# Latents of keys and queries and the output projection's operand turned by transposing DMAs, in a fused hybrid decoder layer

## The chip, the cores and the metric

The kernel runs on the 8 cores of one Trainium2 chip. The batch has 8 sequences; each core computes one whole sequence of 4096 rows, and no core needs anything of another. The time is the device time of the slowest core, in microseconds. A run is one execution of the program on all 8 cores.

Each core has TensorE (PE in the profile: matmuls, and transposes, which are matmuls with an identity matrix), VectorE (DVE), ScalarE (ACT), GpSimd (POOL) and SyncE (SP), which here only issues DMAs; sixteen DMA engines move the data. PSUM, where TensorE writes, has 8 banks of 128 x 512 f32.

## The reference

One decoder layer on x (4096 x 1024 for a core), cut to its steps:

```python
h = rmsnorm(x, pre_norm_mix) * (1 + sc1) + sh1        # sc, sh, g: from silu(c) @ w_ada + b_ada
cq, ckv, kpe, rq, rk, rv, rg = split(h @ w_in)        # 384, 256, 32, 256, 256, 512, 512 columns
# group 1: attention with compressed keys and queries, 8 heads, causal
q = rmsnorm(cq) @ w_q_b        # per head 64 + 32, the 32 turned by position (rope)
kv = rmsnorm(ckv) @ w_kv_b     # per head 64 of key, 64 of value; 32 more of key from rope(kpe)
y1 = rmsnorm(softmax(mask(q @ k.T * 96**-0.5)) @ v)   # 4096 x 512
# group 2: retention, 4 heads, chunks of 128 rows: decayed scores inside a chunk and a carried state
y2 = silu(rg) * groupnorm(retention(rope(rq), rope(rk), rv))   # 4096 x 512
x = x + g1 * rmsnorm(concat(y1, y2) @ w_out)          # output projection, 1024 x 1024
h = rmsnorm(x, pre_norm_ffn) * (1 + sc2) + sh2
x = x + g2 * rmsnorm((silu(h @ w_gate) * (h @ w_up)) @ w_down) # feed-forward, 2816 wide
```

A matmul on TensorE sums over the partitions. So rmsnorm(cq), rmsnorm(ckv) and concat(y1, y2), which are computed with rows on the partitions, must be turned (columns on the partitions) before the matmuls with w_q_b, w_kv_b and w_out.

## The kernel before

The 4096 rows are 8 blocks of 512 (s, sb or t in the code) and 32 tiles of 128 (tb). A plan in Python, `make_plan`, writes one list of named steps, and each engine's program goes through the list and emits its part of each step. The steps that matter here:

- X, N, NP, NS, T: load, norm and turn a tile of x. Z0 to Z4: the input projection's five column groups, Z0 the query latents (384), Z1 the key latents (256) and kpe (32). Z0 and Z1 leave the normed latents of a block in `cqn` and `ckn`, four tiles each. RT, RA, RB, RS, RG, RM, RO: retention of a tile, whose result (f32, 128 x 512) goes to DRAM (`yg_scr`).
- L0, L1, L2: TensorE turns the block's four `ckn` tiles (8 transposes of 128 x 128 into one PSUM bank), the first two thirds of `cqn` (8), and its last third (4) with kpe. ScalarE copies the first two banks out to `ckT` and `cqT`; VectorE copies the third. LO stores kpe's part for the keys of all heads and, if need be, parks `ckT` or `cqT` in DRAM. V and K (values, keys of a block) read `ckT`; QA, QB, QN (queries) read `cqT`. Both are one buffer each: for blocks whose V and K or queries come later (keys of 5 and 6, queries of 6 and 7), LO parks them and CL or CQ reload them.
- S, E, PV: attention. A unit is 128 keys of a head against the block's 512 queries. Up to block 4 an item is one unit, and its exponential on ScalarE (line 1153) writes PS; from block 5 an item is two units, its exponential is 128 x 1024 and writes PT. S is the item's scores on TensorE, PV its values, two items later. HE ends a head, OS and OT end a block's norm; YS stores the block's attention result `Y0` to DRAM (`ym_scr`).
- The output projection, per tile: YL loads a block's attention result into `Y1` (for block 7 it is taken from `Y0` itself), OL loads the retention result into `yg0` or `yg1`; OY on VectorE scales it to bf16 into `ygb`, a single buffer; O1 is eight transposes into one bank, four from Y0 or Y1 and four from `ygb`, and VectorE's copy of the bank to one of two `yT`; O2 is the product with w_out in two halves of 8 matmuls (128 x 512 each); OK reloads x; OQ, OR, OM, OA, OX norm, add and store.
- WL and WO load and fold w_out in 16 pieces through two buffers `wof`: SyncE issues a load when GpSimd has freed its buffer.
- P2T and P2X turn rows for the feed-forward (P2X by DMA transposes); GU is a gate and up step (16 matmuls of 128 x 512), D a down step.

Attention of a block runs beside a *fill*, a list of other steps, which `attend` spreads over the block's items by the costs in `COST`. Fills: attention of blocks 0 to 4 runs beside the projections of blocks 1 to 7 and their keys and queries, that of block 5 beside w_out's loading and the output projection of blocks 0 and 1, that of 6 beside that of 2 and 3, that of 7 beside that of 4 to 6. The output projection of block 7 (tiles 28 to 31) runs between the first gate steps.

The list is not the last word: the tables `MOVED` (one for each engine but SyncE's too) hold a number of places by which the n-th step of a kind is moved on that engine (`turns`). So each engine has an order of its own, and semaphores keep the data right. An engine works through its order strictly: SyncE too, where a DMA whose source is not ready holds every later issue.

A matmul or transpose is recorded on line 883 or 886, a DMA of SyncE on line 1890 or, for a transposing one, on the line that issues it.

## Time and profile before

| | |
|---|---|
| time, median of 3 runs | 1965.95 us (1962.86 to 1969.9) |
| profiled execution | 1963.4 us; its slowest core, core 5, spans 1961.8 us |
| spans of cores 0 to 7 | 1951.0, 1959.3, 1947.3, 1956.3, 1959.5, 1961.8, 1952.8, 1944.3 us |
| TensorE busy | 1837.9 us, 94% of the span, 13520 instructions |
| ScalarE busy | 906.4 us, 46% |
| VectorE busy | 869.1 us, 44% |
| GpSimd busy | 539.0 us, 27% |

All rows below are of core 5. Times in a timeline count from the start of its span. "Busy" of TensorE includes short stops inside a run of matmuls, so a busy TensorE is not one at its peak. The granted clock is the share of its full speed (2.4 GHz) at which TensorE was let run; 0.50 is 1.2 GHz.

### The profile page before, as it was taken

What the parts mean: (1) busy time and instruction counts of PE and PEld (TensorE: products, weight loads), DVE (VectorE), ACT (ScalarE), POOL (GpSimd) and SP (SyncE); (2) the same over time, 40 slices, a digit from 0 to 9 for tenths busy, and PEclk for the clock granted to TensorE, in tenths of its full rate; (3) what the DMA queues carried; (4) which work ended last, traced back from release to release, by engine and by line L of the source; (5) the groups of instructions that cost most, each with busy time, mean ns of one, the idle gap of its engine ahead of it and who ended that gap; (6) DMA issues with size and microseconds to landing.
All of it is one profiled execution on the core that took longest, in us unless ns stands there. A gap on an engine that the chain in (4) does not pass through costs nothing.

```text
span 1961.8 us, 40963 instructions; the slowest of 8 cores (1944.3 to 1961.8 us)
## 1 busy us (share of the span) xinstructions
PE 1837.9 (94%) x13520; PEld 968.4 (49%) x13520; DVE 869.1 (44%) x1942; ACT 906.4 (46%) x1496; POOL 539.0 (27%) x875
## 2 busy tenths in 40 slices
PE   1779889999999899999999999999999999999998
PEld 1344555556565455565554444444444444444443
DVE  4477666786655656555456232122222212122121
ACT  2536477677777688888881221121212212121111
POOL 3264443433423233334333130201102020110202
PEclk9889999999999899999999999999999999999999
DMA  9876543231111633645889650131303112130202
GB/s 213 197 161 144 132 108 91 68 80 53 51 55 50 176 114 129 172 136 159 190 184 175 126 172 0 65 86 39 112 1 123 28 70 81 44 108 1 87 1 75
DMA packets 120113, 199.01 MB, mean 101 GB/s; under 512 B 38248, under 2 KB 69608, under 8 KB 119912
## 3 DMA queue, kind: packets, MB, share of 16 engines
q1 hardware_dynamic: 89384, 163.05, 26.7%
q0 software_dynamic: 30528, 33.36, 11.7%
q8 instruction: 117, 1.92, 0.4%
q14 instruction: 84, 0.69, 0.1%
HBM read 167.67 MB, written 50.53 MB: 111 GB/s over the span
## 4 chain that ended last, share of the span: by engine, by line
PE 84%; DMA 5%; ACT 3%; issue 2%; DVE 2%; SPq 1%; POOL 1%; another core or an unknown queue 0%; POOLq 0%; ACTq 0%; DVEq 0%
PE bank L883 83%; DMA W<-w 2%; PE bank L886 2%; ACT PT L1153 2%; SPq L1890 1%; ACT PS L1153 1%; DMA wof<-wout 1%; DMA cqT<-cqT_scr 1%; DMA xt<-x 1%; DVE rs L1340 0%; DVE KT L1351 0%; POOL qp L1695 0%; DMA kpT_scr<-kpT 0%; POOL lst L1695 0%
## 5 line engine op out<-in xcount | busy, mean ns | idle before, releaser
L883 PE MATMUL bank<-Q,KT 96*128 96x512 bf16 (+3 forms) x1152 | 355.3, 362 | 23.9 <-ACT PS L1153 15.7
L1153 ACT ACTIVATE PT<-bank 128x1024 bf16<-128x1024 f32 x318 | 309.4, 1022 | 59.3 <-PE bank L883 57.8
L1153 ACT ACTIVATE sgt<-bank 128x512 bf16<-128x512 f32 x176 | 105.2, 598 | 469.7 <-PE bank L883 469.7
L883 PE MATMUL bank<-Wd,h1T 128*128 128x512 bf16 x1408 | 305.2, 379 | 0.0
L1340 DVE TENSOR_TENSOR h1T<-bank,sgt 128x512 bf16<-128x512 f32 x176 | 121.6, 691 | 398.8 <-PE bank L883 394.3
L883 PE MATMUL bank<-W,hT 128*128 128x512 bf16 (+2 forms) x1280 | 274.9, 355 | 24.3 <-DMA W<-w 8.1
L1153 ACT ACTIVATE PS<-bank 128x512 bf16<-128x512 f32 x420 | 236.0, 599 | 83.7 <-PE bank L883 81.9
L883 PE MATMUL bank<-h2Ta,KT 128*128 128x512 bf16 x1024 | 222.6, 379 | 0.0
L883 PE MATMUL bank<-h2Tb,KT 128*128 128x512 bf16 x1024 | 221.7, 379 | 0.0
L883 PEld LDWEIGHTS bank<-Wd,h1T 128*128 128x128 bf16 x1408 | 137.7, 98 | 166.2
L883 PEld LDWEIGHTS bank<-W,hT 128*128 128x128 bf16 x1280 | 114.2, 99 | 110.9 <-issue 31.0
L1348 DVE SCALAR_TENSOR_TENSOR tt<-bank,dst,G2b 128x512 f32<-128x512 f32 x64 | 45.1, 746 | 268.7 <-POOL dst L1695 268.7
L1153 ACT ACTIVATE junk<-bank 128x512 bf16<-128x512 f32 x64 | 38.2, 597 | 269.0 <-PE bank L883 269.0
L1695 POOL TENSOR_TENSOR dst<-dst 128x1 f32<-128x1 f32 x32 | 6.2, 193 | 562.8 <-ACT junk L1153 562.8
L883 PEld LDWEIGHTS bank<-h2Tb,KT 128*128 128x128 bf16 x1024 | 100.2, 98 | 120.8
L883 PEld LDWEIGHTS bank<-h2Ta,KT 128*128 128x128 bf16 x1024 | 100.0, 98 | 119.9
L883 PEld LDWEIGHTS bank<-V,PT 128*128 128x128 bf16 x2544 | 118.1, 97 | 68.5 <-issue 1.1
L883 PEld LDWEIGHTS bank<-Q,KT 96*128 96x128 bf16 x1152 | 100.8, 98 | 98.3 <-issue 43.2
L883 PE MATMUL bank<-V,PT 128*128 128x65 bf16 x2544 | 128.7, 193 | 0.0
L883 PE MATMUL bank<-Wo,yT 128*128 128x512 bf16 x512 | 128.6, 379 | 0.1
L883 PEld LDWEIGHTS bank<-V,PS 128*128 128x128 bf16 x1680 | 100.1, 97 | 52.4 <-issue 2.3
L883 PE MATMUL bank<-V,PS 128*128 128x65 bf16 x1680 | 119.2, 193 | 0.6 <-ACT PS L1153 0.5
(190 smaller groups left out, 2240.7 us busy)
## 6 DMA issues: line engine op xcount, KB each, us to landing
xr<-x_scr SPq DMA_DIRECT2D x64, 512.0 KB, 3.9
ox<-x SPq DMA_DIRECT2D x32, 512.0 KB, 4.1
x_scr<-ox SPq DMA_DIRECT2D x32, 512.0 KB, 3.9
...
yg_scr<-yn SPq DMA_DIRECT2D x32, 256.0 KB, 2.1
...
yg<-yg_scr SPq DMA_DIRECT2D x32, 256.0 KB, 3.8
```

What stands on the lines that cost most here:

```text
L883: return pe.matmul(out, lhsT=l, rhs=r, start=first, stop=final, **kw)
L886: return pe.transpose(out=out, in_=src, identity=K.identb)
L1153: return act.activation(out=out, in_=src, func=func, **kw)
L1340: return dve.tensor_tensor(out=out, in0=p, in1=q, op=op)
L1348: return dve.scalar_tensor_tensor(out=out, in0=p, scalar=s, in1=q, op0=op0, op1=op1)
L1695: return pool.tensor_tensor(out=out, in0=p, in1=q, op=op)
L1890: return sp.dma_start(out=out, in_=src).then_inc(K.sem(sem), 16)
```

## The change

For blocks 2 to 7 (`TURNED = 2`) L0 and L1 are gone. In their place SyncE issues CK, four transposing DMAs (128 x 256 each) from `ckn` to `ckT`, and CT, four (128 x 384 each) from `cqn` to `cqT`. L2 turns only kpe there. For all 32 tiles O1 and YL are gone. SyncE issues YA, one transposing DMA (128 x 512) from `ym_scr` in DRAM, or `Y0` for block 7, to the first half of a `yT`, and YB, one from `ygb` to the second half. There are four `yT` where `Y1` stood; `ygb` stays single, and OY of a tile waits until the transposing DMAs of the tile before have landed. O2 waits for both halves of its `yT`. V, K and the queries wait for CK and CT, the next block's Z0 and Z1 too, which overwrite `cqn` and `ckn`. The tables MOVED are new for all engines.

```diff
-        "L0": (0, -6, -2, -8, 0, 0, -8, -27),
...
+        "L0": (0, -6),
...
@@ -440,7 +442,7 @@
 
 
 def latents(sb):
-    return [("L0", sb), ("L1", sb), ("L2", sb), ("LO", sb)]
+    return ([("CK", sb), ("CT", sb), ("L2", sb)] if sb >= TURNED else [("L0", sb), ("L1", sb), ("L2", sb)]) + [("LO", sb)]
 
 
 def keys(t):
@@ -453,15 +455,12 @@
 
 def outproj(first, last):
 
-    out = ([("YL", first)] if first < NB - 1 else []) + [("OL", first * 4), ("OL", first * 4 + 1), ("OY", first * 4), ("O1", first * 4)]
+    out = [("OL", first * 4), ("OL", first * 4 + 1), ("YA", first * 4), ("YA", first * 4 + 1), ("OY", first * 4), ("YB", first * 4)]
     for tb in range(first * 4, last * 4 + 4):
         more = tb < last * 4 + 3
-        s = (tb + 1) // 4
-        turn = more and tb % 4 == 3
-        out += [("OK", tb)] + ([("YL", s)] if turn and s < NB - 1 else []) + [("O2", tb, 0)]
-        out += [("OL", tb + 2)] if tb + 2 < last * 4 + 4 else []
-        out += [("OY", tb + 1)] if more else []
-        out += [("O2", tb, 1)] + ([("O1", tb + 1)] if more else [])
+        out += [("OK", tb)] + ([("YA", tb + 2), ("OL", tb + 2)] if tb + 2 < last * 4 + 4 else []) + [("O2", tb, 0)]
+        out += [("OY", tb + 1), ("YB", tb + 1)] if more else []
+        out += [("O2", tb, 1)]
         out += [("OQ", tb), ("OR", tb), ("OM", tb), ("OA", tb), ("OX", tb)]
     return out
...
-        self.yT = [t(f"yT{i}", 1024, BF16, o + 20480 + 2048 * i) for i in range(2)]
+        self.yT = [t(f"yT{i}", 1024, BF16, (o + 20480 + 2048 * i) if i < 2 else 133120 + 2048 * (i - 2)) for i in range(4)]
...
+
+    def keys_turned(self, t):
+
+        return (self.sem("ck_turned"), 64 * (t - TURNED + 1)) if t >= TURNED else self.gone("L0", t)
+
+    def queries_turned(self, s):
+        return (self.sem("cq_turned"), 64 * (s - TURNED + 1)) if s >= TURNED else self.gone("L1", s)
...
-            for j in range(4):
-                tr(pb[:, j * 128:(j + 1) * 128], K.cqn[j][:, 256:384])
+            if sb < TURNED:
+                for j in range(4):
+                    tr(pb[:, j * 128:(j + 1) * 128], K.cqn[j][:, 256:384])
...
                 if K.kdirect(t):
-                    pe.wait_ge(*K.gone("L0", t))
+                    pe.wait_ge(*K.keys_turned(t))
...
-                    pe.wait_ge(*K.gone("L1", s))
-                    pe.wait_ge(*K.gone("L2", s))
+                    pe.wait_ge(*K.queries_turned(s))
+                    if s < TURNED:
+                        pe.wait_ge(*K.gone("L2", s))
                 else:
                     pe.wait_ge(K.sem("cq_in"), 16 * P.at["CQ", (s,)])
...
-        elif kind == "O1":
-            tb = a[0]
...
-            pe.wait_ge(*K.got("yb", tb))
-            for c in range(4):
-                tr(pb[:, c * 128:(c + 1) * 128], ym[:, j * 512 + c * 128:j * 512 + (c + 1) * 128])
-            for c in range(4):
-                x = tr(pb[:, (4 + c) * 128:(5 + c) * 128], K.ygb[:, c * 128:(c + 1) * 128])
-            x.then_inc(*K.tell_full(*name))
         elif kind == "O2":
             tb, hf = a
             if hf == 0 and not rest:
-                pe.wait_ge(*K.gone("O1", tb))
+                pe.wait_ge(K.sem(f"yT_in{tb % 4}"), 32 * (tb // 4 + 1))
                 if tb == 0:
...
+                    act.wait_ge(*K.queries_turned(tb // 4 - 1))
...
             if tb:
-                dve.wait_ge(*K.full("O1", tb - 1))
+                dve.wait_ge(K.sem(f"yT_in{(tb - 1) % 4}"), 32 * ((tb - 1) // 4 + 1))
             ts(K.ygb, K.yg[tb % 2], K.sv[tb // 4][:, tb % 4:tb % 4 + 1], ALU.mult).then_inc(K.sem("yb"), 1)
-        elif kind == "O1":
-            tb = a[0]
-            dve.wait_ge(*K.full(*name))
-            if tb >= 2:
-                dve.wait_ge(*K.full("O2", tb - 2, 1))
-            cp(K.yT[tb % 2], pb).then_inc(*K.tell_gone(*name))
...
+        elif kind == "CK":
+            sb = a[0]
+            sp.wait_ge(*K.gone("Z1", sb * 4 + 3))
+            if K.kparked(sb):
+                sp.wait_ge(K.sem("ck_out"), 16 * K.kparked(sb))
+            if P.lasttenant[name] is not None:
+                sp.wait_ge(*K.gone("K", P.lasttenant[name], 3))
+            for j in range(4):
+                sp.dma_start_transpose(out=K.ckT.rearrange("p (c n) -> p c n", c=2)[:, :, j * 128:(j + 1) * 128],
+                                       in_=K.ckn[j]).then_inc(K.sem("ck_turned"), 16)
+        elif kind == "CT":
+            sb = a[0]
+            sp.wait_ge(*K.gone("Z0", sb * 4 + 3))
+            sp.wait_ge(K.sem("cq_out"), 16 * K.qparked(sb)) if not K.qdirect(sb - 1) else sp.wait_ge(*K.gone("QN", sb - 1, 3))
+            for j in range(4):
+                sp.dma_start_transpose(out=K.cqT.rearrange("p (c n) -> p c n", c=3)[:, :, j * 128:(j + 1) * 128],
+                                       in_=K.cqn[j]).then_inc(K.sem("cq_turned"), 16)
...
             if not K.kdirect(sb):
-                sp.wait_ge(*K.gone("L0", sb))
+                sp.wait_ge(*K.keys_turned(sb))
                 go(dr["ckT"][sb], K.ckT, "ck_out")
             if not K.qdirect(sb):
-                sp.wait_ge(*K.gone("L1", sb))
+                sp.wait_ge(*K.queries_turned(sb))
                 go(dr["cqT"][sb], K.cqT, "cq_out")
...
-        elif kind == "YL":
-            s = a[0]
-            if s < NB - 1:
...
-                go(K.y1, dr["ym"][s], "ym_in")
+        elif kind == "YA":
+            tb = a[0]
+            b, j = tb // 4, tb % 4
+            if tb < 2:
+                sp.wait_ge(*K.got("xn", 31))
+            elif tb < 4:
+                sp.wait_ge(K.sem("yg_out0"), 256)
+                sp.wait_ge(K.sem("yg_out1"), 256)
...
+            if b < NB - 1:
+                sp.wait_ge(K.sem("ym_out"), 16 * (b + 1))
...
+                rows = K.y0[:, j * 512:(j + 1) * 512]
+            sp.dma_start_transpose(out=K.yT[tb % 4][:, 0:512].rearrange("p (c n) -> p c n", c=4), in_=rows).then_inc(K.sem(f"yT_in{tb % 4}"), 16)
+        elif kind == "YB":
+            tb = a[0]
+            sp.wait_ge(*K.got("yb", tb))
+            if tb < 2:
+                sp.wait_ge(*K.got("xn", 31))
+            elif tb < 4:
+                sp.wait_ge(K.sem("yg_out0"), 256)
+                sp.wait_ge(K.sem("yg_out1"), 256)
+            else:
+                sp.wait_ge(*K.full("O2", tb - 4, 1))
+            sp.dma_start_transpose(out=K.yT[tb % 4][:, 512:1024].rearrange("p (c n) -> p c n", c=4), in_=K.ygb).then_inc(K.sem(f"yT_in{tb % 4}"), 16)
```

The tables' effect at three places. In the rows, `bank` is a PSUM bank and the numbers behind names are the program's buffer numbers.

SyncE, at the seam after the last projected tile (`yn1` is the last retention result; `wof` are w_out's pieces; `cqT` is stored by LO 7 and reloaded by CQ 6; `G1b` is the first gate vector's load). Before:

```order
L1890 DMA wof0_176<-wout 128x512
L1890 DMA kpT_scr<-kpT_119 32x512
L1890 DMA cqT_scr<-cqT_115 128x1536
L1890 DMA yg_scr<-yn1_111 128x512
L1890 DMA G1b_185<-g1_scr 128x1024
L1890 DMA wof1_177<-wout 128x512
L1890 DMA KT_43<-kpT_scr 32x8x512 x2
L1890 DMA wof0_176<-wout 128x512
L1890 DMA cqT_115<-cqT_scr 128x1536
```

Now:

```order
L1884 DMA wof0_175<-wout 128x512
L1884 DMA kpT_scr<-kpT_118 32x512
L1884 DMA cqT_scr<-cqT_114 128x1536
L1884 DMA wof1_176<-wout 128x512
L1884 DMA KT_43<-kpT_scr 32x8x512 x2
L1884 DMA wof0_175<-wout 128x512
L1884 DMA cqT_114<-cqT_scr 128x1536
L1884 DMA yg_scr<-yn1_110 128x512
L1884 DMA G1b_186<-g1_scr 128x1024
```

Ahead of the store of `cqT` stand nine loads of w_out's pieces where eleven stood, the five before CK 7 among them; the yg store and `G1b`, which stood between it and the reload of `cqT`, are behind the reload now.

TensorE, around the first matmuls of block 6's queries (QA 6, `bank3<-cqT,Wq`), at the start of block 5's attention (`Q,KT` scores, `V,PS` values of block 4's last items). Before:

```order
L883 MATMUL bank0<-Q0_88,KT_43 128x512
L883 MATMUL bank1<-V_44,PS3_93 128x65 x4
L883 MATMUL bank1<-V_44,PS4_94 128x65 x4
L883 MATMUL bank1<-V_44,PS5_95 128x65 x4
L883 MATMUL bank0<-Q1_89,KT_43 128x512
L883 MATMUL bank0<-trib_61,identb_60 128x128
L883 MATMUL bank0<-Q1_89,KT_43 128x384
L883 MATMUL bank0<-trib_61,identb_60 128x128
L883 MATMUL bank0<-Q1_89,KT_43 128x128
L883 MATMUL bank0<-trib_61,identb_60 128x128
L883 MATMUL bank1<-Q1_89,KT_43 128x512 x2
L883 MATMUL bank3<-cqT_115,Wq_112 128x512 x3
```

Now:

```order
L888 MATMUL bank0<-Q0_88,KT_43 128x512
L888 MATMUL bank1<-V_44,PS4_94 128x65 x4
L888 MATMUL bank0<-Q0_88,KT_43 128x512
L888 MATMUL bank1<-V_44,PS5_95 128x65 x4
L888 MATMUL bank3<-cqT_114,Wq_111 128x512 x3
L888 MATMUL bank0<-Q0_88,KT_43 128x512
L888 MATMUL bank1<-V_44,PS0_90 128x65 x4
L888 MATMUL bank0<-Q0_88,KT_43 128x512
```

QA 6 has moved up from behind the last value matmuls and first two-unit scores to between items of block 4, six score steps further up.

TensorE, at the turn into the feed-forward (`h2Ta,KT` x16 is one gate and up step, `Wo,yT` x8 a half of O2, `identb` the transposes of O1). Before:

```order
L883 MATMUL bank<-h2Ta,KT 128x512 x16
L886 MATMUL bank<-identb,Y_101 128x128 x4
L886 MATMUL bank<-identb,ygb 128x128 x4
L883 MATMUL bank<-h2Ta,KT 128x512 x16
L883 MATMUL bank<-Wo,yT_178 128x512 x16
L886 MATMUL bank<-identb,Y_101 128x128 x4
L886 MATMUL bank<-identb,ygb 128x128 x4
L883 MATMUL bank<-h2Ta,KT 128x512 x16
L883 MATMUL bank<-Wo,yT_179 128x512 x16
```

Now:

```order
L888 MATMUL bank<-h2Ta,KT 128x512 x32
L888 MATMUL bank<-Wo,yT_177 128x512 x16
L888 MATMUL bank<-Wo,yT_178 128x512 x8
L888 MATMUL bank<-h2Ta,KT 128x512 x16
L888 MATMUL bank<-Wo,yT_178 128x512 x8
L888 MATMUL bank<-h2Ta,KT 128x512 x16
L888 MATMUL bank<-Wo,yT_179 128x512 x8
L888 MATMUL bank<-h2Ta,KT 128x512 x16
L888 MATMUL bank<-Wo,yT_179 128x512 x8
```

The transposes are gone, the two halves of tile 28 stand together, and the first half of tile 29 follows them without a gate step between.

## Rows read from the trace of the kernel before

**Rows 1.** Busy time by stage: us, TensorE busy (matmuls), granted clock, DMA share, GB/s.

```profile
235.00:640.00 405.00, 386.80 (x3810) 1.00 0.27 72
640.00:675.00 35.00, 25.81 (x242) 0.85 0.75 207
675.00:1032.00 357.00, 349.81 (x3982) 1.00 0.57 152
1032.00:1072.00 40.00, 39.98 (x212) 1.00 1.02 181
```

**Rows 2.** Transposes of line 886: count, ns min/median/max, first and last start, shape.

```profile
L886 PE MATMUL bank<-identb,cqn x72: 216/219/220, 242.6 to 635.9; 128*128 128x128 bf16 x72
L886 PE MATMUL bank<-identb,ckn x48: 216/219/222, 241.6 to 633.6; 128*128 128x128 bf16 x48
L886 PE MATMUL bank<-identb,Y x128: 216/219/220, 685.1 to 1068.1; 128*128 128x128 bf16 x128
```

**Rows 3.** TensorE's timeline, block 7's latents: start us, us, engine line, operation.

```profile
633.17 0.61 PE L886 MATMUL bank<-identb,ckn 128*128 128x128 bf16 x8
633.62 0.38 PE L883 MATMUL bank<-Q,KT 96*128 96x512 bf16 x1
```

**Rows 4.** TensorE's timeline around one O1.

```profile
744.86 0.60 PE L883 MATMUL bank<-Q,KT 96*128 96x512 bf16 x2
745.53 0.60 PE L883 MATMUL bank<-Q,KT 96*128 96x512 bf16 x2
746.21 0.39 PE L886 MATMUL bank<-identb,Y 128*128 128x128 bf16 x4
746.43 0.39 PE L886 MATMUL bank<-identb,ygb 128*128 128x128 bf16 x4
746.77 0.59 PE L883 MATMUL bank<-Q,KT 96*128 96x512 bf16 x2
...
747.69 0.59 PE L883 MATMUL bank<-Q,KT 96*128 96x512 bf16 x2
```

**Rows 5.** ScalarE's timeline over the same stretch.

```profile
745.61 3.85 ACT L1153 ACTIVATE PT<-bank 128x1024 bf16<-128x1024 f32 x4 [0.40 <-PE bank L883]
```

**Rows 6.** Tile cqT: ScalarE's copies out of PSUM.

```profile
L1153 ACT ACTIVATE cqT<-bank x8: 1019/1032/1072, 117.3 to 636.1; 128x1024 bf16<-128x1024 bf16 x8
```

**Rows 7.** Tile h2Tb: SyncE's issues of transposing DMAs, and their landing.

```profile
L2098 SPq DMA_TRANSPOSE h2Tb<-xn2b x16: 1217/1221/1700, 1108.2 to 1754.8; - x16
...
DMA to landing us min/median/max: 3.0/3.1/5.9
```

**Rows 8.** Busy times in three us that hold one such transfer.

```profile
1638.00:1641.00 3.00, 3.00 (x16) 1.34 (x15) 1.45 (x2) 1.18 (x3) 0.74 (x2) 1.00 0.45 87
```

**Rows 9.** TensorE's timeline at the seam, with idle time and its releaser.

```profile
662.06 1.44 PE L883 MATMUL bank<-cqT,Wq 128*128 128x512 bf16 x3 [5.83 <-DMA cqT<-cqT_scr]
```

**Rows 10.** Busy times and granted clock just after the wait.

```profile
660.00:664.00 4.00, 1.94 (x5) 0.73 (x6) 0.26 (x1) 0.00 (x0) 1.90 (x3) 0.50 1.00 282
```

**Rows 11.** SyncE's issues at the seam.

```profile
642.27 0.37 SPq L1890 DMA_DIRECT2D cqT_scr<-cqT  x1
...
643.31 1.55 SPq L1890 DMA_DIRECT2D G1b<-g_scr  x1
...
647.51 2.67 SPq L1890 DMA_DIRECT2D cqT<-cqT_scr  x1
```

**Rows 12.** TensorE's timeline at the turn into the feed-forward.

```profile
1031.92 7.07 PE L883 MATMUL bank<-h2Ta,pre 128*128 128x512 bf16 x32
...
1046.17 3.62 PE L883 MATMUL bank<-Wo,yT 128*128 128x512 bf16 x16
```

**Rows 13.** VectorE's timeline: ygb of tile 28.

```profile
1039.70 0.47 DVE L1344 TENSOR_SCALAR ygb<-yg,sv 128x512 bf16<-128x512 f32 x1
```

**Rows 14.** DMA issues of 1023 to 1070 us: count, KB each, us to landing.

```profile
yg<-yg_scr SPq DMA_DIRECT2D x2, 256.0 KB, 8.8
```

More of the change, by code:

```diff
@@ L34 @@
 LOOK = 2
+TURNED = 2
 def bcast(v, dims):
@@ L1209, in scalar_program @@
             if tb >= 4 and tb % 4 == 0:
[L1210 to L1211 removed]
+                if tb <= 4 * TURNED:
+                    act.wait_ge(*K.full("L1", tb // 4 - 1))
+                    act.wait_ge(*K.full("L2", tb // 4 - 1))
+                else:
+                    act.wait_ge(*K.queries_turned(tb // 4 - 1))
             if tb >= 2:
@@ L1218, in scalar_program @@
             if tb >= 4 and tb % 4 == 0:
-                act.wait_ge(*K.full("L0", tb // 4 - 1))
+                if tb <= 4 * TURNED:
+                    act.wait_ge(*K.full("L0", tb // 4 - 1))
+                else:
+                    act.wait_ge(*K.keys_turned(tb // 4 - 1))
             if tb >= 2:
@@ L1519, in vector_program @@
                 dve.wait_ge(K.sem("kp_out"), 16 * sb)
-                dve.wait_ge(K.sem("cq_out"), 16 * K.qparked(sb)) if not K.qdirect(sb - 1) else dve.wait_ge(*K.gone("QN", sb - 1, 3))
-            cp(K.cqT[:, 1024:1536], pb[:, 0:512])
+                if sb < TURNED:
+                    dve.wait_ge(*K.gone("QN", sb - 1, 3))
+            if sb < TURNED:
+                cp(K.cqT[:, 1024:1536], pb[:, 0:512])
             cp(K.kpT[0:32, :], pb[0:32, 512:1024]).then_inc(*K.tell_gone(*name))
@@ L2058, in sync_program @@
                 sp.wait_ge(*K.got("yn", 31))
-                sp.wait_ge(*K.full("L1", 7))
+                sp.wait_ge(*K.keys_turned(7))
+                sp.wait_ge(*K.queries_turned(7))
                 sp.wait_ge(*K.full("L2", 7))
@@ L2094, in sync_program @@
             if sb == 1:
-                sp.wait_ge(*K.full("O1", 31))
+                sp.wait_ge(*K.full("O2", 31, 1))
             else:
```

33 lines of the change are left out of this document (12 added, 21 removed), and 271 rows, old and new, of the table MOVED.

## The prediction, written before the changed kernel ran

> **What bounds the kernel now.** The page's busy times come first: TensorE stands far above the others. Then the busy times by stage [rows 1]. From 235 to 640 us (blocks 2 to 7 are projected while attention of blocks 0 to 4 runs) TensorE is busy 386.8 of 405 us; from 675 to 1032 us (attention of blocks 5 to 7 with the output projection between) 349.8 of 357; the seam 640 to 675 is the exception, 25.8 of 35, at a granted clock of 0.85. Everything the change touches lies in 235 to 1072 us. The rest, the opening and some 890 us of feed-forward, stays.
>
> "Busy" flatters TensorE in 675 to 1032: it contains short waits that no idle time shows. The timeline of 745 to 750 us [rows 4] has them. Two score matmuls and eight value matmuls, one item, take 745.53 - 744.86 = 0.67 us. Four transposes take 746.43 - 746.21 = 0.22 us. So after the eight of them TensorE is free at 746.65, yet the next scores start at 746.77, and the ones after that at 747.69 where 746.77 + 0.67 = 747.44 would do: 0.12 + 0.25 = 0.37 us lost, while ScalarE runs four exponentials back to back, 3.85 us, 0.96 each [rows 5]. TensorE and ScalarE take turns as the limit within one 128-row tile of the output projection.
>
> **Removed: TensorE's transposes.** Between 200 and 700 us there are 72 of cqn and 48 of ckn [rows 2], all of blocks 2 to 7. O1 is 128 of Y [rows 2] and as many of ygb, 256. Each occupies the stream for 0.055 us: eight of ckn from 633.17 to 633.62 [rows 3], four in 0.22 us [rows 4]. The 0.219 us of a row [rows 2] is its latency; they overlap. Sum: 120 x 0.055 = 6.6 us, 256 x 0.055 = 14.1 us, 20.7 in all. The page "TensorE: Matmul & The Clock Gate" of the Trainium skill, Part 4, gives about 275 ns for a transpose in a kernel; by that 376 would give back 103 us. Our rows have a fifth of it, because they run in a stream, and I go by the rows.
>
> What comes back of it. Latents, 6.6 us: TensorE is 95% busy there; I take 5.5. O1 of tiles 0 to 27, 28 x 0.44 = 12.3 us: none, if ScalarE is the limit around each; 12.3 + 28 x 0.37 = 22.7 if the waits just counted go too, which the new order may bring, for in it a half of O2 stands every two items. ScalarE's floor in this stage is 318 exponentials x 0.96 = 305 us, TensorE's 318 x 0.67 + 28 x 3.45 + 12.3 = 322 and by my estimate some 17 for queries, keys and the first gate step, against 357 there: neither is at its floor. I take 11. O1 of tiles 28 to 31, 4 x 0.44 = 1.8 us, comes back whole, since TensorE is busy all of 1032 to 1072 [rows 1].
>
> ScalarE loses its copies of cqT and ckT, about 1.03 us each [rows 6], twelve: 12.4 us of its work in a stage where it is seldom the limit. I take 1 us, between 0 and the 18 us that TensorE idles there. VectorE's yT copies hide behind TensorE: 0.
>
> **Added: 112 transposing DMAs.** The nearest row is the feed-forward's, 128 x 1024: SyncE issues one in 1.22 us, it lands 3.1 us after the issue begins [rows 7], and one filled the sixteen DMA engines for 0.45 x 3 = 1.35 us [rows 8]. A quarter to a half of that size should issue in 0.3 to 0.6 us and land in about 3; here a 128-row tile adds two halves, again 1.35 us of the engines per 10 us, where they are 57% used [rows 1]. Output tiles have four yT buffers, and SyncE asks for a tile's halves two to three tiles (over 20 us) ahead: hidden, cost 0, and 28 x (landing + 1.2 - 10) if a landing exceeds 9 us.
>
> Latents: V of a block now waits for CK, which SyncE issues behind other work. Four issues and a landing are at most 4 x 0.6 + 3.1 = 5.5 us. For block 2 the new order puts seven more score steps ahead of V. For block 7 it doesn't: CK 7 stands behind five loads of w_out that each wait for GpSimd, V 7 comes three score steps after L2. I charge +1 us; 0 to 6.
>
> **The seam.** QA 6 waited 5.83 us for cqT's reload [rows 9] and then ran at a granted clock of 0.50 [rows 10], its three matmuls taking 1.44 us; some 1.7 us go there: 7.5 us with the wait. Its chain on SyncE: store of cqT at 642.27, G1b at 643.31, reload issued at 647.51 [rows 11], landed by 662. The new order stores cqT two w_out loads earlier and puts the reload ahead of G1b, but wants it earlier as well: QA 6 stands six score steps further up. If the landing stays as it is, these six wait behind it, +4.5 us; if it is as short as 3 us, the stall goes, -7.5. I take the reload 3 us earlier at issue and 2 us shorter without G1b ahead: -4.
>
> **The turn into the feed-forward.** Here is the new wait. ygb is one buffer; OY of tile t+1 on VectorE now waits until YB of tile t has *landed*, where O1 freed it in 0.4 us. Behind OY 29 on VectorE stand the evictions of gate steps, and TensorE needs them. Count from 1031.92, when TensorE starts gate step 2 [rows 12]. Gate step and 16 matmuls of O2 cost 3.45 each (1031.92 to 1046.17 is four of them and 0.44). ygb of tile 28 is ready at 1039.70 + 0.47 [rows 13], at 8.3. With a landing L, yT of 28 is there at 8.3 + L; TensorE wants it at 4 x 3.45 = 13.8. Tile 29 is there 0.6 + L later, wanted 3.45 later, as O2 of 28 and of 29 now follow directly. L = 3.1: no stall. The loads of yg in that stretch took 8.8 us [rows 14], four 1 MB weight loads beside them and the engines full, 1.02 of their time [rows 1]: L = 8.8 gives 3.3 + 5.9 = 9.2 us. YB moves half of yg's bytes; with L = 6 it is 0.5 + 3.2 = 3.7. I take +3.7.
>
> **Sum:** -5.5 - 11 - 1.8 - 1 + 1 - 4 + 3.7 = -18.6 us. The profiled execution took 1963.4 us (span 1961.8 and 1.6 around it), 2.5 under the median 1965.95 of the runs. Against the median: 1947.
>
> **Rivals.**
> A, the waits go too: 6.6 + 22.7 + 1.8 + 7.5 = 38.6 less the 3.7, -35: 1931. For it: the O2 halves spread evenly. Against: ScalarE's floor is close, and fewer TensorE matmuls per item make more items ScalarE's.
> B, ScalarE is the limit in blocks 5 to 7: the 11 shrink to 3: -10.6, 1955. For it: the waits of rows 4. Against: the floors above.
> C, slower: the single ygb at the turn under full DMA engines. At L = 15 the four tiles stall 9.5, 12.2, 5.3 and 1.8 us, 29 in all, against 22.3 gained elsewhere: +6.5, 1972. It decides from about L = 13. For it: engines at 1.02 of their time. Against: 8.8 us for twice the bytes.
> D, the DMA's transposes are serial at a price per 128 x 128 block. If one took 1.31 us, a tile's eight would take 10.5 us, the present pace of a tile (9 x 0.67 + 3.45 + 0.44 + 0.37 = 10.3): blocks 5 to 7 give nothing, the turn costs 5.7 with L = 7: -5.5 - 1.8 - 1 + 1 - 4 + 5.7 = -5.6, and late tiles some 2 more, 1962. Against: eight blocks landed 3.1 us after issue. This is what "VectorE: DVE Perf Modes" of the Trainium skill, The three transpose paths, would give with its 1309 ns for the DMA and 390 for TensorE; its rules name TensorE for 128 x 128 where PSUM will do. The trace disagrees with it as a rate.
>
> **How the numbers follow.** Forecast 0.60 (1938 to 1957), A 0.14, B 0.11, C 0.10, D 0.05. The range takes the forecast, B, and A to its upper half: 1930 to 1966, leaving out C and the lower half of A. Faster or slower counts from 0.3%, 5.9 us, about what a measurement tells: faster below 1960. The forecast's, A's and nearly all of B give 0.80; same 0.09 (D, tails); slower 0.11 (C, tail).
>
> **What would show it.** Right: TensorE's count falls by 376; no wait on yT before tile 28; the stretch of blocks 5 to 7 is 9 to 14 us shorter; L of YB near 6 us at the turn and a wait of 2 to 5 us before O2 of tile 29; QA 6 waits under 4 us. Wrong: waits of TensorE for cqT or ckT of more than 3 us in blocks 2 to 5, DMA transposes of 128 x 512 that take much over 0.7 us of the engines, or ScalarE's share in 675 to 1032 rising to near 1.

## The result, and where the time went

The changed kernel takes 2019.6 us, median of 6 runs (the kernel before beside it 1969.6): a ratio of 1.0254, 95% interval 1.0230 to 1.0279. One of the six, 2207.9 us, ran with a lower granted clock on the cores of one die and is left out of the ratio. The forecast was 1947, its range ended at 1966. The kernel is slower by 50 us where 19 were to be gained.

The page of the changed kernel (its slowest core is core 3, that of the kernel before was core 5): its head, its busy times and its packets, and under them the packets of the kernel before:

```profile
span 2019.4 us, 40215 instructions; the slowest of 8 cores (1995.2 to 2019.4 us)
PE 1838.6 (91%) x13144; PEld 956.5 (47%) x13144; DVE 850.5 (42%) x1904; ACT 900.2 (45%) x1484; POOL 536.9 (27%) x875
DMA packets 170815, 207.64 MB, mean 103 GB/s; under 512 B 89848, under 2 KB 121208, under 8 KB 170616
```

```profile
DMA packets 120113, 199.01 MB, mean 101 GB/s; under 512 B 38248, under 2 KB 69608, under 8 KB 119912
```

TensorE has 13144 matmuls, 376 fewer, as the change says, and yet 1838.6 us of busy time where it had 1837.9. The 376 blocks of 128 x 128 that DMAs now turn bring 51,600 packets of under 512 bytes (89,848 against 38,248), some 137 a block. The busy times by stage, over the stretches of [rows 1] and with its columns:

```profile
235.00:640.00 405.00, 372.38 (x3512) 0.97 0.32 77
675.00:1032.00 357.00, 329.09 (x3584) 0.99 0.69 166
1032.00:1072.00 40.00, 36.75 (x368) 0.96 0.71 137
```

From 235 to 640 us TensorE is busy 372.4 us instead of 386.8, from 675 to 1032 us 329.1 instead of 349.8, and the granted clock, 1.00 there before, is below it. Fewer matmuls, more idle time: it waits. Since the same work now comes later, stretches are better cut by the work than by time. Attention has 738 exponentials on ScalarE, in the same order in both kernels; the start of the n-th, in us, is a milestone:

| exponential | before | after | later by | within the stretch |
|---|---|---|---|---|
| 1st | 181.8 | 184.1 | 2.3 | 2.3 |
| 101st | 357.7 | 374.9 | 17.3 | +15.0 (latents of blocks 2 and 3) |
| 301st | 559.6 | 577.6 | 18.0 | +0.7 |
| 401st | 640.4 | 665.9 | 25.6 | +7.6 (latents of blocks 6 and 7) |
| 521st | 780.2 | 802.1 | 21.9 | -3.7 (QA 6) |
| 541st | 803.6 | 832.9 | 29.3 | +7.4 (tiles 9 and 10) |
| 738th | 1029.3 | 1061.4 | 32.1 | +2.8 |
| end of the span | 1961.8 | 2019.4 | 57.6 | +25.5 (the turn) |

The table compares core 5 with core 3. In the mean of the eight cores the same stretches change by +14.6, -0.2, +5.8, -1.5, +6.7, +2.2 and, at the turn, +23.5 us, so the loss isn't one core's. Four stretches hold it. In TensorE's timeline (start, duration, line, operation, in brackets the idle time before it and what ended it) the stops in them, and that of QA 6, are these:

```profile
256.76 2.72 PE L888 MATMUL bank<-Wv,ckT 128*128 128x512 bf16 x6 [8.03 <-DMA ckT<-ckn]
...
334.61 1.01 PE L888 MATMUL bank<-Wv,ckT 128*128 128x512 bf16 x2 [3.94 <-DMA ckT<-ckn]
...
578.37 0.38 PE L888 MATMUL bank<-Q,KT 96*128 96x512 bf16 x1 [3.78 <-ACT PS L1145]
...
662.19 1.01 PE L888 MATMUL bank<-Wv,ckT 128*128 128x512 bf16 x2 [3.38 <-DMA ckT<-ckn]
...
680.79 1.44 PE L888 MATMUL bank<-cqT,Wq 128*128 128x512 bf16 x3 [4.00 <-DMA cqT<-cqT_scr]
...
825.21 1.87 PE L888 MATMUL bank<-Wo,yT 128*128 128x512 bf16 x4 [3.89 <-DVE mo L1349]
...
1103.23 3.15 PE L888 MATMUL bank<-Wo,yT 128*128 128x512 bf16 x7 [23.74 <-DMA yT<-ygb]
```

Block 2's V waits 8.03 us for ckT, block 3's 3.94, block 7's 3.38. At 578 the releaser is ScalarE, but ScalarE stood behind its next Z0, which waited 6.38 us for the transposing DMAs that read `cqn`, as the row below has it. QA 6 waits 4.00 us (5.83 before, [rows 9]). At 825 O2 of tile 10 waits for VectorE's eviction of the tile before (`mo`), and VectorE stands at OY 13, which may not overwrite the single `ygb` before YB 12 has landed; that landing took 13.7 us. At the turn 23.74 us. The rows behind the stops at 578 and at 825:

```profile
576.79 0.49 ACT L1145 ACTIVATE cqn<-bank 128x384 bf16<-128x384 f32 x1 [6.38 <-DMA cqT<-cqn]
...
823.86 0.49 DVE L1342 TENSOR_SCALAR ygb<-yg,sv 128x512 bf16<-128x512 f32 x1 [3.44 <-DMA yT<-ygb]
```

After the longest stops TensorE runs at about half clock for a while, 0.53 and 0.50 in the two stretches below, and its matmuls take longer. That adds busy time where transposes were taken away; that it is the whole of the difference isn't shown.

```profile
256.00:262.00 6.00, 5.24 (x14) 1.93 (x15) 1.38 (x2) 2.39 (x4) 0.00 (x0) 0.53 0.45 134
1103.00:1107.00 4.00, 3.77 (x9) 1.31 (x10) 1.11 (x3) 0.00 (x0) 0.00 (x0) 0.50 0.33 79
```

**The DMAs themselves.** The transposing DMAs by line: the issue's duration on SyncE as minimum, median and maximum in ns. Under them, from the same views, the time to landing of CK's and of YB's.

```profile
L1956 SPq DMA_TRANSPOSE ckT<-ckn x24: 1156/1215/2216, 243.8 to 659.7; - x24
L1963 SPq DMA_TRANSPOSE cqT<-cqn x24: 1165/1227/2493, 237.6 to 633.4; - x24
L2037 SPq DMA_TRANSPOSE yT<-ym_scr x28: 1173/1214/2233, 554.8 to 984.5; - x28
L2037 SPq DMA_TRANSPOSE yT<-Y x4: 1261/3716/6270, 1067.2 to 1077.0; - x4
L2048 SPq DMA_TRANSPOSE yT<-ygb x32: 1173/1175/5581, 701.3 to 1117.2; - x32
...
DMA to landing us min/median/max: 2.3/2.3/8.8
DMA to landing us min/median/max: 2.4/3.0/20.1
```

128 x 256, 128 x 384 and 128 x 512 all take SyncE 1.2 us to issue in the median, as 128 x 1024 does in [rows 7]. Four CT and four CK of a block are 10 us of SyncE's queue. A landing of these two is 2.3 us at best and 20.1 at worst. ("Advanced Engine Details and Errata" of the Trainium skill, X-Bar Transpose (TRN2), says that transpose DMAs on TRN2 are as fast as regular ones. For a landing at its best the trace agrees: 2.3 us for 64 KB and 2.4 for 128 KB turned, 2.5 for a plain load of `yg` (256 KB) in the same kernel. For the issue it doesn't: a plain one takes 0.33 us, as the next rows show.) At the turn both stretch. SyncE there:

```profile
1065.76 0.33 SPq L1884 DMA_DIRECT2D G2b<-g_scr  x1
1067.24 15.55 SPq L2037 DMA_TRANSPOSE yT<-Y  x4
1082.94 5.58 SPq L2048 DMA_TRANSPOSE yT<-ygb  x1
```

and the DMA issues of 1060 to 1105 us (count, KB each, us to landing):

```profile
Wd<-wd POOLq DMA_DIRECT2D x4, 1024.0 KB, 26.8
yT<-Y SPq DMA_TRANSPOSE x4, 20.4
```

VectorE's row for that tile's `ygb`:

```profile
1073.30 0.48 DVE L1342 TENSOR_SCALAR ygb<-yg,sv 128x512 bf16<-128x512 f32 x1
```

A plain load (G2b, 512 KB) is issued in 0.33 us; the plain load of `yg` behind YB 28 takes 2.18, so plain issues stretch here too. The four YA take 15.55 together (1.3, 1.6, 6.3 and 5.8), and YB of tile 28, whose `ygb` was there at 1073.8, is issued only at 1082.94, takes 5.58 to issue and lands after 20.1, at 1103.0. Four 1 MB loads of w_down are on their way at the same time. So TensorE's wait is 9 us of queue and 20 of issue and landing, less what TensorE had to do meanwhile.

### The profile page after: what moved, and what is told of

The parts are those of the page before. It is cut to its first block, busy times and chain, and to the rows that moved or that the text cites. A ratio compares the mean times of both kernels' runs of the same rounds, so it can differ in the third digit from the quotient of the medians.

```text
span 2019.4 us, 40215 instructions; the slowest of 8 cores (1995.2 to 2019.4 us)
## 1 busy us (share of the span) xinstructions
PE 1838.6 (91%) x13144; PEld 956.5 (47%) x13144; DVE 850.5 (42%) x1904; ACT 900.2 (45%) x1484; POOL 536.9 (27%) x875
## 2 busy tenths in 40 slices
DMA packets 170815, 207.64 MB, mean 103 GB/s; under 512 B 89848, under 2 KB 121208, under 8 KB 170616
## 4 chain that ended last, share of the span: by engine, by line
PE 76%; DMA 8%; SPq 5%; ACT 4%; issue 3%; DVE 2%; POOL 2%; another core or an unknown queue 0%; POOLq 0%; ACTq 0%; DVEq 0%
PE bank L888 75%; SPq L1884 3%; DMA yT<-ygb 2%; ACT PT L1145 2%; DMA waf<-w_ada 2%; SPq L2037 1%; PE bank L891 1%; DMA xt<-x 1%; SPq L1963 1%; SPq L1956 1%; DMA cqT<-cqT_scr 1%; ACT PS L1145 1%; DMA bb<-b_ada 1%; DVE rs L1338 0%; DMA ckT<-ckn 0%
## 5 line engine op out<-in xcount | busy, mean ns | idle before, releaser
L888 PE MATMUL bank<-Q,KT 96*128 96x512 bf16 (+3 forms) x1152 | 359.8, 366 | 37.2 <-ACT PS L1145 18.3
L1145 ACT ACTIVATE PT<-bank 128x1024 bf16<-128x1024 f32 x318 | 309.9, 1023 | 57.8 <-PE bank L888 56.6
L888 PE MATMUL bank<-W,hT 128*128 128x512 bf16 (+2 forms) x1280 | 279.4, 360 | 21.1 <-ACT cqn L1145 6.8
```

Of the source, the lines that this page charges most:

```text
L888: return pe.matmul(out, lhsT=l, rhs=r, start=first, stop=final, **kw)
L1145: return act.activation(out=out, in_=src, func=func, **kw)
```

## The experiments

All ratios are to the kernel before, run beside. In the runs that undo or do one part, every other instruction kept its PSUM bank and its place in its engine's order: the plan was built once as it was, then built again with each step's bank given and the edit applied.

**Is the removal worth anything?** `one_tr`, the kernel before with

```diff
 # O1 (and L0, L1 of blocks 2 to 7 in the same way)
-            for c in range(4):
-                tr(pb[:, c * 128:(c + 1) * 128], ym[:, j * 512 + c * 128:j * 512 + (c + 1) * 128])
-            for c in range(4):
-                x = tr(pb[:, (4 + c) * 128:(5 + c) * 128], K.ygb[:, c * 128:(c + 1) * 128])
+            x = tr(pb[:, 0:128], K.ygb[:, 0:128])
```

Expected:

> The kernel before, with one transpose instead of eight in each O1 (32) and in each L0 and L1 of blocks 2 to 7 (12), and copies that repeat the one block they find: 308 transposes fewer on TensorE, nothing added, the copies as long as before. It leaves out part of the turning, so that its time is only the worth of the removal. If TensorE's stream is the limit around them, as the prediction's sum has it: 308 x 0.055 = 17 us shorter, 12 to 17 with what idles anyway. If ScalarE is the limit in blocks 5 to 7: -4 for the latents, -1.5 for the last four tiles, near nothing else, some -6 us.

Measured 0.9991, interval 0.9975 to 1.0007: 308 transposes fewer are worth 1.8 us, between 5 gained and 1 lost. TensorE's timeline of this kernel at the place of [rows 4] shows why:

```profile
745.05 0.41 PE L883 MATMUL bank<-V,PT 128*128 128x65 bf16 x8
745.29 0.22 PE L886 MATMUL bank<-identb,ygb 128*128 128x128 bf16 x1
745.86 0.59 PE L883 MATMUL bank<-Q,KT 96*128 96x512 bf16 x2 [0.35 <-ACT PT L1152]
746.77 0.59 PE L883 MATMUL bank<-Q,KT 96*128 96x512 bf16 x2
```

One transpose stands where eight stood, and the next scores start 745.86 - 745.29 = 0.57 us after it, as they started 746.77 - 746.21 = 0.56 us after the first of eight. The time of O1 is now idle time, 0.35 us, ended by ScalarE's exponential. The same holds elsewhere: behind 21 of the 28 O1 of tiles 0 to 27 this kernel's next scores wait for ScalarE. From the 441st to the last exponential it takes 342.4 us, the kernel before 342.8. ScalarE need not be busy all the time to be the limit: it is in just those items in which O1 stood. The prediction's rival B had this for blocks 5 to 7 and still gave 3 us. Where no exponential stands beside them, transposes do give their time back: from the last exponential to the end, with the last four O1 in it, the mean of the eight cores falls from 932.8 to 931.5 us.

**Which part costs what?** `lat_only` (CK and CT only), `out27` (YA and YB of tiles 0 to 27 only), `turn_only` (YA and YB of tiles 28 to 31 only), each from the kernel before:

```diff
 # lat_only, on SyncE: what is issued ahead of which step
+ANCHOR = {("CS", 3): [("CT", 2)], ("RO", 10): [("CK", 2)], ("CS", 4): [("CT", 3), ("CK", 3)], ("CS", 5): [("CK", 4), ("CT", 4)],
+          ("CS", 6): [("CK", 5), ("CT", 5)], ("CS", 7): [("CK", 6)], ("LO", 6): [("CT", 6)], ("RO", 30): [("CT", 7)], ("WL", 7): [("CK", 7)]}
 # out27, on SyncE: a tile's two halves ahead of the retention load two tiles on
+            if n[0] == "OL" and 2 <= n[1] < 30:
+                out += [("YA", n[1] - 2), ("YB", n[1] - 2)]
 # turn_only, on SyncE behind G2L
+        order[i:i] = [("YA", 28), ("YA", 29), ("YA", 30), ("YA", 31), ("YB", 28), ("OL", 30), ("YB", 29), ("OL", 31), ("YB", 30), ("YB", 31)]
```

> Only the latents of blocks 2 to 7 are turned by DMAs (CK, CT); the output projection stays on TensorE, and every other instruction keeps the order and the PSUM bank that it had in the kernel before. Theory 1 (SyncE's queue: 1.2 us for each of eight issues per block, whatever the size, then the landing, and V and the next block's Z0 wait): 10 to 25 us slower than before, with waits of TensorE for ckT of 5 to 9 us at block 2 and more at others. Theory 2 (the loss of the full change is the turn and the new order alone): within 3 us of before.

> Only the output projection's operand of tiles 0 to 27 is turned by DMAs (YA and YB, a pair right before the load of tile t + 2 on SyncE); tiles 28 to 31 and all latents stay on TensorE, and every other instruction keeps the order and the PSUM bank that it had in the kernel before. The removal alone gave nothing measurable in these blocks, since O1 stood in time in which TensorE waits for ScalarE. So: within 4 us of the kernel before if the landings are hidden; +5 to +15 if SyncE's 56 issues of 1.2 us make loads or the halves late, with waits of TensorE for yT.

> The kernel before, in which only tiles 28 to 31 of the output projection, at the turn into the feed-forward, are turned by DMAs, issued in the changed kernel's order (four attention halves, then tile 28's retention half); all else keeps order and bank. Theory 1 (the four 1 MB loads of w_down fill the engines, issues and landings stretch): a wait of TensorE of 15 to 25 us before tile 28's O2 and the kernel 15 to 25 us slower than before. Theory 2 (the stall at the turn is a child of the changed kernel's new order): under 6 us slower.

Measured: lat_only 1.0106 (1.0084 to 1.0128), 21 us; out27 1.0055 (1.0036 to 1.0074), 11 us; turn_only 1.0139 (1.0103 to 1.0174), 27 us. Together 3.0%, where the whole change costs 2.5% (1.0230 to 1.0279); its new order may hide a part, which no run separates. The costliest wait of each in TensorE's timeline, lat_only, out27 and turn_only in turn:

```profile
254.16 1.01 PE L948 MATMUL bank<-Wv,ckT 128*128 128x512 bf16 x2 [14.16 <-DMA ckT<-ckn]
```

```profile
799.79 1.44 PE L947 MATMUL bank<-Wo,yT 128*128 128x512 bf16 x3 [7.53 <-DMA yT<-ygb]
```

```profile
1073.35 1.87 PE L935 MATMUL bank<-Wo,yT 128*128 128x512 bf16 x4 [24.09 <-DMA yT<-ygb]
```

lat_only wants V of block 2 right after the latents and waits 14.16 us; the change's own order had moved V behind more score steps and waits 8.03. In both, two 1 MB loads of w_ada are under way there, and the four CK of block 2 land after 5.3 to 11.8 us (6.2 to 8.8 in the changed kernel) where most later ones take 2.3. out27 came out above the 4 us that hidden landings would have given, and in one place only: 7.53 us before tile 9's O2, with two 1 MB loads of gate weights beside it. (The expectations below speak of tile 8 there; it is tile 9.) YB 9 was issued at 785.96, only 6.3 us before TensorE wanted it, behind 10 us of small loads for the queries on SyncE, and landed 13.7 us later. How much of the wait is the queue's and how much the loads' no run separates. SyncE's issue of YB 9, and the DMA issues of 780 to 801 us:

```profile
785.96 2.51 SPq L2122 DMA_TRANSPOSE yT<-ygb  x1
...
pre<-wu POOLq DMA_DIRECT2D x1, 1024.0 KB, 19.2
yT<-ym_scr SPq DMA_TRANSPOSE x2, 13.3
yT<-ygb SPq DMA_TRANSPOSE x2, 8.9
```

**Number of issues or number of blocks?** `merged`, the changed kernel with

```diff
-            for j in range(4):
-                sp.dma_start_transpose(out=K.ckT.rearrange("p (c n) -> p c n", c=2)[:, :, j * 128:(j + 1) * 128],
-                                       in_=K.ckn[j]).then_inc(K.sem("ck_turned"), 16)
+            sp.dma_start_transpose(out=K.ckT.rearrange("p (b n) -> p b n", b=8), in_=K.cknall).then_inc(K.sem("ck_turned"), 16)
```

and the same for `cqn`.

> The changed kernel, in which the four transposing DMAs of a block's key latents are one (128 x 1024, ckT then ordered by tile), and those of its query latents one (128 x 1536): two issues for each block where there are eight. Theory 1 (an issue holds SyncE 1.2 us whatever its size): each CK and CT takes SyncE 1.2 to 1.5 us instead of 5, TensorE's waits for ckT and those behind ScalarE's Z0 (8.0, 3.9, 3.8, 3.4 us in the changed kernel) fall to half or less, 10 to 15 us faster than the changed kernel. Theory 2 (what counts is the bytes or blocks of 128 x 128 that are turned, a serial rate): one issue then takes as long as four, no gain.

Measured 1.0206 (1.0186 to 1.0227), against 1.0254 (1.0230 to 1.0279) some 9 us better. SyncE's issues of all blocks, and under them those of block 2:

```profile
L1957 SPq DMA_TRANSPOSE ckT<-ckn x6: 1222/1399/3855, 237.3 to 636.7; - x6
L1962 SPq DMA_TRANSPOSE cqT<-cqn x6: 1362/1492/4941, 231.6 to 612.1; - x6
...
231.63 4.94 SPq L1962 DMA_TRANSPOSE cqT<-cqn  x1
237.33 3.85 SPq L1957 DMA_TRANSPOSE ckT<-ckn  x1
```

1.40 and 1.49 us in the median for four times the data; V 2 still waits 4.16 us: these two were issued beside the 1 MB loads of w_ada, took 4.94 and 3.85 and landed after 11.0 and 9.5. The gain is just under the 10 to 15 us that were expected; that SyncE's time goes by the number of issues is clear from the medians.

**What makes the turn?** `ygb2`, the changed kernel with two buffers `ygb`:

```diff
-                dve.wait_ge(K.sem(f"yT_in{(tb - 1) % 4}"), 32 * ((tb - 1) // 4 + 1))
-            ts(K.ygb, K.yg[tb % 2], ...
+                dve.wait_ge(K.sem(f"yT_in{(tb - 2) % 4}"), 32 * ((tb - 2) // 4 + 1))
+            ts(K.ygb[tb % 2], K.yg[tb % 2], ...
```

> The changed kernel with two buffers ygb instead of one, so that the retention half of a tile can be scaled while the half before is still being turned. Rival C of the prediction (the single ygb makes the stall at the turn): TensorE's wait of 24 us falls below 8, some 16 us faster than the changed kernel. The queue theory (tile 28's own halves are late, behind four slow issues): TensorE's first wait at the turn stays 18 to 24 us, the kernel gains 0 to 5 us.

```profile
1090.46 3.91 PE L888 MATMUL bank<-Wo,yT 128*128 128x512 bf16 x10 [22.37 <-DMA yT<-ygb]
```

22.37 us, and 1.0250 (1.0222 to 1.0279): the single buffer is not what makes the turn. It does cost something before: from the 521st to the 541st exponential, where OY 13 stood behind YB 12, the mean of the eight cores falls from 30.1 to 26.8 us (23.4 in the kernel before). `turn_order` issues YB 28 right behind YA 28, ahead of the other YA:

```diff
+        order[i:i] = [("YB", 28), ("YA", 29), ("OL", 30)]          # behind YA 28
+        order[i:i] = [("YA", 30)]                                  # behind YB 29; YA 31 behind YB 30
```

> The changed kernel, with one edit in SyncE's order at the turn into the feed-forward: the retention half of tile 28 is issued right behind its attention half, ahead of the other three tiles' attention halves, and these one tile later each. Theory 1 (SyncE's queue holds YB 28 behind four slow issues, 15.6 us): YB 28 is issued some 10 us earlier, TensorE's wait falls from 24 to 12 to 16 us, the kernel is 8 to 12 us faster than the changed one. Theory 2 (the engines are full, and the landing takes until the weight loads are through, whenever it is issued): the wait stays over 20 us.

```profile
1083.42 6.36 PE L942 MATMUL bank<-Wo,yT 128*128 128x512 bf16 x16 [8.16 <-DMA yT<-ygb]
1097.09 3.15 PE L942 MATMUL bank<-Wo,yT 128*128 128x512 bf16 x7 [7.31 <-DMA yT<-ygb]
```

The first wait falls to 8.16 us, and tile 29 then waits 7.31: 15.5 together, within the 12 to 16 us that were expected. The 8 to 12 us that the kernel was to gain were not there: the stretch from the last exponential to the end is only 4.4 us shorter (953.6 against 958.0), and the ratio, 1.0246 (1.0225 to 1.0266), can't be told from the changed kernel's. YB 28 and YB 29 still take 13.6 and 12.9 us to land. `late_wd` and `late_wd2` move the four loads of w_down on GpSimd:

```diff
 # engine "pool": FL d 0 to 3 taken out, and put
+        i = order.index(("FL", "g", 5))          # late_wd: ahead of the last gate weights
+        i = order.index(("OA", 28)) + 1          # late_wd2: behind tile 28's last step
```

> The changed kernel, with one edit in GpSimd's order: the four 1 MB loads of w_down that run during the turn are issued behind tile 30's last step on GpSimd, when the output projection is nearly done. Theory 1 (the transposing DMAs are slow there only because those loads fill the sixteen engines): issues go back to about 1.2 us each and landings to 3 to 5 us, TensorE's wait of 24 us falls under 6, the kernel is 18 to 25 us faster than the changed one, unless the first down step then waits for its weights. Theory 2 (transposes out of SBUF, or several in a row, are slow by themselves): the wait stays near 20 us.

> The changed kernel with the four loads of w_down issued on GpSimd right behind tile 28's last step there: after the last retention half was issued, and before the loads that the last gate steps need, which late_wd held up. If the loads are the whole cause at the turn: no wait of TensorE above 3 us from 1060 us to the end, and a last stretch (last exponential to the end) of 932 to 936 us where the changed kernel has 958; 20 to 26 us faster than the changed kernel. If the loads must run in that place, the waits for them come back later: 950 us as in late_wd.

SyncE in late_wd at the turn, and below it TensorE's first O2 there and what came instead:

```profile
1064.37 5.55 SPq L2087 DMA_TRANSPOSE yT<-Y  x4
1071.04 1.19 SPq L2098 DMA_TRANSPOSE yT<-ygb  x1
...
1076.45 1.89 PE L938 MATMUL bank<-Wo,yT 128*128 128x512 bf16 x8
...
1147.64 2.72 PE L938 MATMUL bank<-h2Ta,late 128*128 128x512 bf16 x6 [8.86 <-DMA late<-wg]
```

The same four YA take 5.55 us instead of 15.55 and YB 28 1.19 instead of 5.58; YB 28 lands after 2.9 us; TensorE doesn't wait for yT at all. Here the expectation on the total missed: the kernel stayed at 1.0250 (1.0226 to 1.0274), because the last gate weights, issued behind the w_down loads, then came 8.86 and 6.04 us late. late_wd2 puts them in the gap between: no wait over 3 us from 1060 us on, 932.7 us from the last exponential to the end as in the kernel before (932.5), and 1.0146 (1.0114 to 1.0179). So 1.1% of the 2.5% is this one collision, and it is the loads that make it. ("DMA: Bandwidth & Descriptors" of the Trainium skill, Queues, rings and completion order, says that a DMA engine takes turns between its queues packet by packet. The some 550 small packets of a 128 x 512 transpose (four blocks at 137) would then each wait for a larger packet of a load. That the loads are the cause is shown; that it is by such turns is argued only.)

**The seam.** `seam_before`, the kernel before with the reload of cqT (CQ 6) right behind its store (LO 7) on SyncE:

```diff
+        order.remove(("CQ", 6))
+        order.insert(order.index(("LO", 7)) + 1, ("CQ", 6))
```

> The kernel before, with one edit in SyncE's order: the reload of cqT for QA 6 stands right behind the store of cqT, ahead of the last retention store, G1b, the loads of w_out and the keys' loads. If the wait of TensorE for that reload (5.8 us on core 5, 0 to 5.4 on others) is worth its length on the slowest core: 3 to 6 us faster than before. If what now comes later (w_out, block 7's keys) takes its place, no change or up to 3 us slower.

0.9995 (0.9976 to 1.0015). The wait of 5.83 us is gone from TensorE's timeline, and two others stand in its place:

```profile
669.31 0.59 PE L931 MATMUL bank<-Wv,ckT 128*128 128x512 bf16 x2 [1.40 <-DMA ckT<-ckT_scr]
...
683.30 1.89 PE L931 MATMUL bank<-Wo,yT 128*128 128x512 bf16 x8 [1.69 <-POOL Wo L1746]
```

So the 7.5 us of [rows 9, 10] were not to be had; of the 4 that the prediction took nothing clear of noise shows, though the interval leaves room for them (4.7 us gained to 3 lost).

**With the costs out, does the change pay?** `lat_merged` does the latents alone with two issues a block, keys first; `lat_best` and `all_best` change its last entry:

```diff
-          ... ("RO", 10): [("CK", 2)] ... ("RO", 30): [("CT", 7)], ("WL", 7): [("CK", 7)]}      # lat_only
+          ... ("CS", 3): [("CK", 2), ("CT", 2)] ... ("RO", 30): [("CK", 7), ("CT", 7)]}          # lat_merged, best
+          ... ("CS", 3): [("CK", 2), ("CT", 2)] ... ("WL", 7): [("CK", 7), ("CT", 7)]}           # lat_best, all_best
+        order.remove(("FL", "u", 0))                                        # best, all_best, on GpSimd
+        order.insert(order.index(("OA", 10)) + 1, ("FL", "u", 0))
+        order.remove(("FL", "g", 0))                                        # all_best
+        order.insert(order.index(("OA", 8)) + 1, ("FL", "g", 0))
```

> As lat_only (the latents alone by DMA, in the order of the kernel before), with one transposing DMA for a block's keys and one for its queries, keys first, and block 7's ahead of w_out's loads. Queue theory: lat_only's waits for ckT (14.2 us at block 2, 5.7 at block 7) fall to 4 and 0, the 1.06% over the kernel before falls to 0.2 to 0.5%. If bytes or blocks set the time, it stays at 0.8% or more.

1.0058 (1.0031 to 1.0085), a little above the expected 0.2 to 0.5%. V of block 2 waits 2.46 us. Up to the 401st exponential it is level with the kernel before (639.8 against 640.4 us). From the 101st to the 401st, on seven of its eight cores, it takes some 280.5 us where the kernel before takes 282.9 (one_tr 282.2): here the latents' removal, ScalarE's copies with it, gives 2.4 us back. Then:

```profile
630.87 2.21 SPq L2038 DMA_TRANSPOSE ckT<-ckn  x1
635.68 16.36 SPq L1967 DMA_DIRECT2D wof<-wout  x9
658.75 2.60 SPq L1967 DMA_DIRECT2D cqT<-cqT_scr  x1
...
672.30 1.44 PE L950 MATMUL bank<-cqT,Wq 128*128 128x512 bf16 x3 [15.79 <-DMA cqT<-cqT_scr]
```

CK 7 stood ahead of w_out's loads and held SyncE until 630.87, when block 7's `ckn` was ready; the nine loads began 14.6 us later than in the kernel before (621.12), the reload of cqT 11.2 us later (647.51), and QA 6 waited 15.79. That was this run's order, not the DMA. `lat_best` puts CK 7 and CT 7 between those loads, and CQ 6 behind LO 7. `best` and `all_best` add tiles 0 to 27:

> As lat_merged, with CK 7 and CT 7 between w_out's loads (behind the seventh) instead of ahead of them, where they held SyncE until 630 us and made QA 6 wait 15.8 us, and with the reload of cqT right behind its store. If the latents' cost is only a matter of SyncE's order and of the number of issues: QA 6's wait under 5 us, the time of the kernel before or up to 0.3% less, as the milestones of lat_merged were level with it up to 640 us. If the removal of 120 transposes and 12 copies of ScalarE were worth the 6.5 us that the prediction took: 0.3% faster or more.

> All that the other runs point to, in the order of the kernel before: latents merged (two issues for a block, keys first), tiles 0 to 27 of the output projection by DMA, tiles 28 to 31 on TensorE, and one of the two 1 MB loads of gate weights that met tile 8's halves moved three tiles on. Since the removal of transposes alone gave nothing measurable, the best to be had is the time of the kernel before: 0 to +0.4%. If freeing TensorE were worth something once its costs are gone, it would be faster by 0.3% or more.

> As lat_best, and tiles 0 to 27 of the output projection by DMA too, with both 1 MB loads of gate weights moved out of the way of tile 8's halves (behind GpSimd's last steps of tiles 8 and 10); tiles 28 to 31 on TensorE. 344 of the 376 transposes are gone. If TensorE waits for ScalarE in their place in blocks 5 to 7, as the run without them showed: the time of lat_best, within 0.3%, plus what waits at tile 8 are left. If their 12 us come back once nothing is late: 0.4% or more under lat_best.

lat_best: 1.0010 (0.9992 to 1.0028), the time of the kernel before; its longest wait is 3.89 us, for the reload of ckT. all_best: 1.0030 (1.0014 to 1.0045), slower by a little; a wait of 5.65 us for tile 0's retention half at 690 us is left in its profile. Of best there is no ratio, only its profiled execution: a span of 1975.3 us, with lat_merged's wait for cqT in it, 16.04 us, as it has lat_merged's order. With most of the costs out, removing 120 transposes and twelve of ScalarE's copies comes out even, and removing 344 gives no more. No version that turns by DMA beat the kernel before.

## Why the prediction was wrong, step by step

- **Removed, O1 in blocks 5 to 7 (-11).** The largest step, and wrong. "None, if ScalarE is the limit around each" was its lower end, and that end is the measured one: 342.4 against 342.8 us. I had seen the waits of [rows 4] and argued from the floors of a whole stage (305 and 322 of 357 us) that neither engine is the limit. An average over items says nothing of the item in which the transposes stood. Rival A, in which the waits would go too, falls with this step: in one_tr they are still there.
- **Removed, O1 of tiles 28 to 31 (-1.8).** Right in the main: one_tr gives back 1.3 us there, in the mean of the eight cores.
- **Removed, latents (-5.5) and ScalarE's copies (-1).** Too large: one_tr gives 0.7 us back between the 101st and the 401st exponential, lat_merged 2.4; blocks 2 and 3 lie outside this stretch. On the whole kernel lat_best gains nothing: 0.1% slower, interval 0.1% faster to 0.3% slower.
- **The issue ("should issue in 0.3 to 0.6 us").** Scaled by size from [rows 7]; it doesn't scale: 1.2 us from 128 x 256 to 128 x 1024. The landing, "in about 3", was right in the median (2.3 for CK, 3.5 for CT, 3.0 for YB) and wrong beside large loads. The latents' 48 issues (24 CK and 24 CT) hold SyncE 48 x 1.2 = 58 us, where 48 x 0.45 = 22 were assumed.
- **V waits (+1; 0 to 6).** 8.03, 3.94 and 3.38 us of waits for ckT, and 3.78 through ScalarE's Z0 behind CT, of which the prediction did not speak. lat_only: 21 us.
- **Halves of tiles 0 to 27 hidden (0).** TensorE did not wait for a yT before tile 28, as forecast, and from tile 4 on a YB was issued 24 us or more ahead of its O2. But YB 12's landing of 13.7 us held VectorE through the single `ygb`, and TensorE behind it: +6.7 us from the 521st to the 541st exponential in the mean of the cores. The prediction counted the single `ygb` only at the turn. In out27's own order a YB goes out only some 10 to 14 us ahead, and tile 9 waited 7.53 us; by the formula (landing + 1.2 - 10) it would have been 4.9.
- **The turn (+3.7).** The right place and the right kind of cost, mis-sized: L was taken as 6, YB 28 took 20 from its issue, and was issued 9 us late, since its own queue held it behind four issues of 15.55 us together, which the prediction did not count. Rival C had the sign and 29 us at L = 15, measured 27 in turn_only. That the two sizes are close is luck: it gave the stall to the single ygb over four tiles, and it was one wait for YB 28. ygb2 shows that the single ygb isn't the cause, late_wd2 that the loads of w_down are. Its chance, 0.10, was too small: [rows 14] had shown a plain load at 8.8 us under the same loads.
- **The seam (-4).** QA 6 waited 4.00 instead of 5.83 us (the stretch from the 401st to the 521st exponential is 1.5 us shorter in the mean of the cores), and seam_before shows no gain clear of noise from the whole wait.
- **Rival D**, serial turning at 1.31 us a block, falls: 128 x 1536 in one issue, twelve blocks, landed in 4.0 us in the median (merged).

The sum with what the runs show: latents +21, tiles 0 to 27 +11, turn +27, each net of what its removal gives back, are 59, and the change costs 50. The 9 us between are what is left over; that the change's own order saves them is a guess, and the places may also overlap otherwise.
